# Writing out the hardware loops of a gather stage and of a two-layer block

## Chip, cores and metric

One core of one Trainium2 chip. The metric is the device time of one execution in microseconds; the kernel before has a median of 1151.24 us over 3 runs (1149.43 to 1151.47).

## What is computed

Two transformer blocks on 256 tokens of width 1024, all in float32. The first block has modulated attention (neighbourhood and dilated) and then a product-key layer of experts (PEER); the second block has two layers, each a gated linear attention beside a causal attention. The expert layer is what the middle of the kernel spends its time on; cut to its core:

```python
top_v, top_i = lax.top_k(sc, 16)            # per token, head and half: 16 of 128 keys
best_v, best_j = lax.top_k(cand_v, 16)      # of the 256 sums, the best 16
ids = jnp.take_along_axis(cand_id, best_j, axis=-1)
gates = jax.nn.softmax(best_v, axis=-1)     # 8 heads x 16 = 128 experts a token
ub = jnp.take(u_tab, ib, axis=0)
a = jnp.einsum('td,ted->te', xb, ub)
w = gb * jax.nn.gelu(a, approximate=False)
vb = jnp.take(v_tab, ib, axis=0)
y = jnp.einsum('te,ted->td', w, vb)
```

The second block, for each of its two layers: a norm, one product with w_in into nine parts, chunked linear attention over 64-token chunks, causal attention over 128-token blocks, and a product with w_out added to x.

## The kernel before, in words

The program is written by hand, engine by engine: each of the five engines has one function with its own instruction order, and semaphores tie them together. There is no scheduler; the order on an engine is the order of the code.

**Expert stage.** The 256 tokens are two tiles of 128 partitions; each tile has 128 expert slots, so 256 slots in all, in 32 groups of 8 (GROUP, NG). A slot is one row of u_tab and one of v_tab for each of the 128 tokens. GpSimd gathers both with indirect DMAs (u_rows and v_rows, issued at L769), u one group ahead of v; both land in rings of 16 rows (the first 8 groups use 8 of them). VectorE takes the dot product of each u row with the token (product, L2040), and after a group multiplies the gelu with the gates (weights, L2045). ScalarE computes the gelu (L991) and turns the 8 weights into diagonal matrices (diagonals, L997 and L998). TensorE multiplies each diagonal with its v row into two PSUM banks, two products of 512 columns a slot (peer_group, L1490 waits, L1492 products).

A *piece* is 4 groups. While VectorE takes the products of piece k it also finds the experts of piece k+1, one step between two products (choose, L1957 to L2008): copies, maxima, indices, then the ids. These ids release GpSimd's later gathers.

**Loops of the stage.** VectorE: pieces 0, 1, 4 and 7 are written out, pieces 2 and 3 are one hardware loop of two turns (L2118), pieces 5 and 6 another (L2135). ScalarE has the same division (L1076, L1079). TensorE: groups 0 to 7 are written out with the last steps of the router between them; then a loop over pairs of groups, four turns for tile 0 and seven for tile 1 (L1515); the last two groups are written out. In a loop the waits compare with a register, so each turn computes the values (lines L331, L458, L997, L1490 and the loops' own lines), and steps_done issues a wait of its own (wait_alone, L609) when the chain of steps has a turn:

```python
def steps_done():
    chain.wait()
    if chain.turn is not None:
        wait_alone(dve)
```

chain.loop and chain.end_loop keep the count of VectorE's or ScalarE's own steps across turns.

**Second block.** One function layer(l) on each engine. On SyncE (weights, L706), ScalarE (L1209) and VectorE (L2342) layer 0 stands in a hardware loop of one turn and layer 1 is written out behind it; on TensorE and GpSimd both layers are written out.

Of the kernel before, what the change touches and what calls it, by code (L numbers as in the profile page):

```python
# [28 lines left out]
NT = S // P  # L29
# [16 lines left out]
NG = NT * SLOTS // GROUP  # L46
DEEP = 8
CLOSING = 4
PIECES = NT * PH // 2
# [3 lines left out]
LAYERS = 2  # L53
# [292 lines left out]
def program(nc, x, c, ada_w, ada_b, norm1_g, w_in, na_rpb, out_norm_na_g, out_norm_dil_g, w_out, norm2_g,  # L346
# [4 lines left out]
    with ctx:  # L351
# [233 lines left out]
        def claim(pe, job, l=None):  # L585
            b, n = banks.before(job, l)
            if l is not None or n > 0:
                pe.wait_ge(bank_free[b], n)
            return bank[b]

        def full(ins, job):
            ins.then_inc(bank_full[banks.jobs[job][0]], 1)

        def await_full(eng, job, l=None):
            b, n = banks.before(job, l)
            eng.wait_ge(bank_full[b], n + 1)
            return bank[b]
# [16 lines left out]
        def chunk_dram(w, l, a, b):  # L614
            return w[l, :, a:b].rearrange("(k p) n -> p k n", p=P)
# [16 lines left out]
        def slot512(n):  # L632
            return wring[:, n, :].rearrange("p (k m) -> p k m", k=KD)
# [20 lines left out]
        @block.sync  # L654
        def _(sp):
            occupant = {}
            for n, (w, a, job, place) in enumerate(W1):
                if place in occupant:
                    before = occupant[place]
                    if before[0] == "ada":  # L660
                        sp.wait_ge(ada_summed, before[1] + 1)
                    else:
                        await_full(sp, before)
                occupant[place] = job
                src, k = chunk_dram(w, 0, a, a + 512), 0
                if n < 4:
                    k = KD // 2
                    sp.dma_start(slot512(place)[:, 0:k, :], src[:, 0:k, :]).then_inc(first_half_landed[n], 16)
                sp.dma_start(slot512(place)[:, k:, :], src[:, k:, :]).then_inc(w_landed[place], 16)
                if job == ("first", 1):  # L670
                    for qt in range(NT):
                        await_full(sp, ("O", 1, qt))
                    sp.dma_start(third_queries, chunk_dram(peer_wq, 0, 1024, 1536)).then_inc(queries_landed[2], 16)
            await_full(sp, ("ada", 11))
            sp.wait_ge(rows_ready, 4 * NT)
            sp.dma_start(fourth_queries, chunk_dram(peer_wq, 0, 1536, 2048)).then_inc(queries_landed[3], 16)

            def layer_chunk(n, l):
                dst, s = wring[:, n % 4, :], w_landed[n % 4]
                if n == 3:  # L680
                    sp.dma_start(dst[:, 0:1536].rearrange("p (k m) -> p k m", k=2),
                                 w_uq_2[l].rearrange("(k p) n -> p k n", p=P)).then_inc(s, 16)
                    sp.dma_start(dst[:, 1536:2560], w_ukv_2[l]).then_inc(s, 16)
                elif n == 1:
                    d = dst.rearrange("p (k m) -> p k m", k=KD)
                    sp.dma_start(d[:, :, 0:LR], chunk_dram(w_in_2, l, O_LR, O_LR + LR)).then_inc(s, 16)
                    sp.dma_start(d[:, :, LR:LR + CW], chunk_dram(w_in_2, l, O_C, O_C + CW)).then_inc(s, 16)
                elif n == 0:
                    d, src = dst.rearrange("p (k m) -> p k m", k=KD), chunk_dram(w_in_2, l, 0, 512)
                    sp.dma_start(d[:, :, 0:256], src[:, :, 0:256]).then_inc(half_chunk_landed, 16)  # L690
                    sp.dma_start(d[:, :, 256:512], src[:, :, 256:512]).then_inc(s, 16)
                else:
                    w, a = {2: (w_in_2, O_V), 4: (w_in_2, O_GG), 5: (w_in_2, O_MG),
                            6: (w_out_2, 0), 7: (w_out_2, 512)}[n]
                    sp.dma_start(dst.rearrange("p (k m) -> p k m", k=KD), chunk_dram(w, l, a, a + 512)).then_inc(s, 16)

            sp.wait_ge(u_free, NG * GROUP)
            for n in range(4):  # L700
                if n == 2:
                    await_full(sp, ("peer", NT - 1, 1))
                if n == 3:
                    sp.wait_ge(x_ready, NT + 3)
                layer_chunk(n, 0)
            with sp.Fori(0, LAYERS - 1) as l:  # L706
                for n in range(4, CPL):
                    await_full(sp, LAST2[n - 4], l)
                    layer_chunk(n, l)
                for n in range(4):  # L710
                    await_full(sp, LAST2[n + 4], l)
                    layer_chunk(n, l + 1)
            for n in range(4, CPL):
                await_full(sp, LAST2[n - 4], LAYERS - 1)
                layer_chunk(n, LAYERS - 1)

            sp.wait_ge(x_ready, NT * (3 + LAYERS) - 1)
            sp.dma_start(out[0, 0:P, :], xrow[:, 0, :]).then_inc(out_done, 16)
            sp.wait_ge(last_half_left, 1)
            sp.dma_start(out[0, P:S, 0:512], xrow[:, 1, 0:512]).then_inc(out_done, 16)  # L720
            sp.wait_ge(x_ready, NT * (3 + LAYERS))
            sp.dma_start(out[0, P:S, 512:1024], xrow[:, 1, 512:1024]).then_inc(out_done, 16)
            sp.wait_ge(out_done, 48)
# [126 lines left out]
        def _(act):  # L850
            chain = Chain(act, act_step)
# [221 lines left out]
            piece(0, first=True, early=0)  # L1073
            piece(1, early=1)
            rows_to_psum(1)
            with act.Fori(2, PIECES // NT) as k:  # L1076
                piece(k)
            piece(PIECES // NT, finish=True)
            with act.Fori(PIECES // NT + 1, PIECES - 1) as k:  # L1079
                piece(k)  # L1080
            piece(PIECES - 1, last=True)
            evac_T("zT", 0, [0])
# [123 lines left out]
                    squares([xrow[:, 0, :]], [4], junk)  # L1206
                    evac_T("zT", l + 1, [0])

            with act.Fori(0, LAYERS - 1) as l:  # L1209
                chain.loop(l, 43)  # L1210
                layer(l)
                chain.end_loop(LAYERS - 1)
            layer(LAYERS - 1, last=True)


# [1 line left out]
        def _(pe):  # L1217
# [282 lines left out]
            for t in range(NT):  # L1500

                if t == 0:
                    pe.wait_ge(zeros_set, 1)
                for half in range(2):
                    pb = claim(pe, ("peer", t, half))
                    pe.matmul(pb[:, :], zeros, hrow[:, t, half * 512:(half + 1) * 512], start=True, stop=False,
                              skip_group_check=True)
                if t == 0:
                    for n, jobs in enumerate(late_router()):
                        peer_group(n, n % 2, t)  # L1510
                        for job in jobs:
                            router_step(job)
                    for n in range(len(late_router()), DEEP):
                        peer_group(n, n % 2, t)
                with pe.Fori(max(t * NG // 4, DEEP // 2), (t + 1) * NG // 4 - t) as m:  # L1515
                    for b in range(2):
                        peer_group(m * 2 + b, b, t, m)
                if t == 1:
                    peer_group(NG - 2, 0, t)
                    transpose_tile("zT", 0, 4 * NT, 0)  # L1520
                    peer_group(NG - 1, 1, t, closing=True)
                for half in range(2 if t == 0 else 0):
                    pb = bank[banks.jobs[("peer", t, half)][0]]
                    full(pe.matmul(pb[:, :], zeros, hrow[:, t, half * 512:(half + 1) * 512], start=False, stop=True,
                                   skip_group_check=True), ("peer", t, half))
# [206 lines left out]
        def _(dve):  # L1732
            chain = Chain(dve, dve_step)
# [380 lines left out]
            half = PIECES // NT  # L2114
            await_rows(0)
            piece(0, 0, True, first=True, awaited=[("sc", 0, 2)])
            piece(1, 0, True, awaited=[("sc", 0, 3)] + [("sc", 1, g) for g in range(4)])
            with dve.Fori(2, half) as k:  # L2118
                chain.loop(k - 2, 42)
                piece(k, 0, True)  # L2120
                chain.end_loop(half - 2)
            release_rows(0)
            await_rows(1)

# [7 lines left out]
                    layer_norm(0, 0, None, NT + 2)  # L2132

            piece(half, 1, True, finish=finish_tile_0)
            with dve.Fori(half + 1, PIECES - 1) as k:  # L2135
                chain.loop(k - (half + 1), 42)
                piece(k, 1, True)
                chain.end_loop(half - 2)
            piece(PIECES - 1, NT - 1, False)
            release_rows(1)  # L2140

# [197 lines left out]

                        layer_norm(l + 1, 0, l * 5 + 10, l * NT + 3 * NT + 1)  # L2340

            with dve.Fori(0, LAYERS - 1) as l:  # L2342
                chain.loop(l, 58)
                layer(l)
                chain.end_loop(LAYERS - 1)
            layer(LAYERS - 1, last=True)


# [24 lines left out]
```

## Time and profile before

| | |
|---|---|
| median of 3 runs | 1151.24 us (1149.43 to 1151.47) |
| profiled execution: span from first to last instruction | 1229.3 us; what lies around it is not shown |
| TensorE busy | 1009.4 us, 82% |
| VectorE busy | 638.0 us, 52% |
| GpSimd busy | 534.5 us, 43% |
| ScalarE busy | 274.1 us, 22% |
| read from HBM | 360.08 MB, 294 GB/s over the span |

The page also cuts the span in 40 slices of 30.7 us; each digit is a share in tenths:

```profile
PE   4999999799888519767867857777579999999998
DVE  6447676684754339636737646664443324311532
ACT  4022322112211102111105111110111253313540
PEclk9999999899989859979779868887778999999999
DMA  9997765899999989989999989898989736333300
```

The first slices are the first block's attention and the router, slices 8 to 31 the expert stage with the DMA engines nearly full, the last nine the second block, where TensorE is full and the DMA engines are not. PEclk is the granted TensorE clock in tenths of full speed. The profiled execution is one execution and longer than the runs, so stretches of it are compared with one another first.

### The profile page before, as it was taken

The numbers are of one execution on the slowest core, as the hardware profiler recorded it, in microseconds if no ns is written. First come the engines' busy times: TensorE is split into PE (matmuls) and PEld (weight loads), VectorE is DVE, ScalarE is ACT, GpSimd is POOL, SyncE is SP. The second block draws the span as 40 slices with busy tenths as digits, with TensorE's granted clock in tenths as the row PEclk, the third lists the DMA queues.
The fourth block names the chain that finished last, engine by engine and source line by source line (L and its number), as shares of the span: only waits on it lengthen the run. The fifth ranks groups of instructions, "written<-read, shape, count | busy, mean of one in ns | idle before, by whom it ended". The sixth has DMA issues, their size and how long they took to land.

```text
span 1229.3 us, 11227 instructions
## 1 busy us (share of the span) xinstructions
PE 1009.4 (82%) x3303; PEld 544.6 (44%) x3303; DVE 638.0 (52%) x1482; ACT 274.1 (22%) x741; POOL 534.5 (43%) x589
## 2 busy tenths in 40 slices
PE   4999999799888519767867857777579999999998
PEld 4768557554443204323323323323224645566454
DVE  6447676684754339636737646664443324311532
ACT  4022322112211102111105111110111253313540
POOL 1300003566666757667657667575766001200100
PEclk9999999899989859979779868887778999999999
DMA  9997765899999989989999989898989736333300
GB/s 346 308 371 253 277 212 163 318 366 336 356 365 362 413 340 357 373 334 400 347 353 398 350 347 408 325 413 335 412 342 364 269 137 206 95 111 137 137 1 34
DMA packets 123697, 361.75 MB, mean 294 GB/s; under 512 B 13464, under 2 KB 20256, under 8 KB 123520
## 3 DMA queue, kind: packets, MB, share of 16 engines
q0 software_dynamic: 76000, 276.39, 59.3%
q1 hardware_dynamic: 45008, 82.97, 19.1%
q10 hardware_dynamic: 2640, 1.81, 0.5%
q8 instruction: 22, 0.36, 0.1%
q14 instruction: 27, 0.22, 0.0%
HBM read 360.08 MB, written 1.05 MB: 294 GB/s over the span
## 4 chain that ended last, share of the span: by engine, by line
PE 74%; issue 14%; DVE 5%; another core or an unknown queue 3%; DMA 2%; ACT 2%; POOL 0%; DVEq 0%; POOLq 0%; ACTq 0%
PE bank L1492 36%; PE bank L1536 13%; PE bank L1256 9%; PE bank L1305 2%; PE bank L1246 2%; PE bank L1237 2%; DVE R L1784 1%; PE bank L1574 1%; PE bank L1346 1%; DMA small<-in_c 1%; PE bank L1322 1%; PE bank L1438 1%; PE bank L1417 1%; PE bank L1269 1%
## 5 line engine op out<-in xcount | busy, mean ns | idle before, releaser
L1492 PE MATMUL bank<-wring,R 128*128 128x512 f32 x496 | 238.9, 628 | 54.6 <-issue 53.0
L2040 DVE CUSTOM_DVE_ANT_0 wring<-wring,bank 128x1024 f32<-128x1024 f32 x160 | 194.2, 1218 | 150.2 <-DMA wring<-in_peer_u,ids 108.7
L769 POOL DMA_INDIRECT wring<-in_peer_v,ids x160 | 152.2, 951 | 125.4 <-issue 61.2
L1492 PEld LDWEIGHTS bank<-wring,R 128*128 128x128 f32 x496 | 98.2, 200 | 191.4 <-issue 186.8
L769 POOL DMA_INDIRECT wring<-in_peer_u,ids x160 | 152.9, 956 | 52.0 <-issue 44.2
L1536 PE MATMUL bank<-wring,hT 128*128 128x512 f32 (+1 forms) x384 | 167.4, 588 | 3.0 <-ACT R L1187 2.5
L1492 PE MATMUL bank<-R,modb 128*128 128x512 f32 x192 | 93.8, 635 | 58.3 <-ACT modb L998 38.2
L808 POOL TENSOR_SCALAR small<-small 128x2 f32<-128x2 f32 (+3 forms) x16 | 3.1, 194 | 304.4 <-ACTq L865 160.7
L1536 PEld LDWEIGHTS bank<-wring,hT 128*128 128x128 f32 x384 | 71.1, 190 | 83.8 <-issue 79.6
L1492 PE MATMUL bank<-hT,modb 128*128 128x512 f32 x96 | 63.2, 758 | 50.9 <-issue 49.1
L1492 PEld LDWEIGHTS bank<-R,modb 128*128 128x128 f32 x192 | 38.7, 203 | 111.6 <-issue 72.6
L1256 PE MATMUL bank<-hT,wring 128*128 128x256 f32 x320 | 78.2, 402 | 9.4 <-issue 7.4
L2040 DVE CUSTOM_DVE_ANT_0 R<-R,bank 128x1024 f32<-128x1024 f32 x48 | 58.2, 1218 | 33.2 <-DMA R<-in_peer_u,ids 23.7
L1256 PEld LDWEIGHTS bank<-hT,wring 128*128 128x128 f32 x320 | 63.7, 202 | 21.9 <-issue 10.9
L2040 DVE CUSTOM_DVE_ANT_0 modb<-modb,bank 128x1024 f32<-128x1024 f32 x48 | 57.8, 1216 | 24.4 <-DMA modb<-in_peer_u,ids 22.8
L1492 PE MATMUL bank<-wring,modb 128*128 128x512 f32 x128 | 59.1, 611 | 8.0 <-issue 6.3
L991 ACT ACTIVATE small<-small 128x8 f32<-128x8 f32 x32 | 6.7, 209 | 256.5 <-issue 146.4
L998 ACT ACTIVATE modb<-const,small 128x128 f32<-128x128 f32 x128 | 39.6, 389 | 95.4 <-issue 39.6
L1492 PEld LDWEIGHTS bank<-hT,modb 128*128 128x128 f32 x96 | 21.6, 228 | 88.4 <-issue 88.4
L998 ACT ACTIVATE R<-const,small 128x128 f32<-128x128 f32 x124 | 38.5, 389 | 92.3 <-issue 49.3
L1755 DVE SCALAR_TENSOR_TENSOR modb<-wring,small,modb 128x512 f32<-128x512 f32 x64 | 48.1, 752 | 20.2 <-DMA wring<-in_ada_w 16.4
L769 POOL DMA_INDIRECT R<-in_peer_v,ids x48 | 45.6, 951 | 22.6 <-issue 13.0
(292 smaller groups left out, 1326.4 us busy)
## 6 DMA issues: line engine op xcount, KB each, us to landing
wring<-in_w_in SPq DMA_DIRECT2D x12, 2048.0 KB, 12.1
wring<-in_ada_w SPq DMA_DIRECT2D x8, 2048.0 KB, 13.5
wring<-in_w_out SPq DMA_DIRECT2D x6, 2048.0 KB, 10.4
wring<-in_ada_w SPq DMA_DIRECT2D x8, 1024.0 KB, 14.7
wring<-in_peer_wq SPq DMA_DIRECT2D x2, 2048.0 KB, 7.9
wring<-in_w_in SPq DMA_DIRECT2D x4, 1024.0 KB, 10.6
wring<-in_w_in SPq DMA_DIRECT2D x2, 1792.0 KB, 12.6
wring<-in_peer_u,ids POOLq DMA_INDIRECT x160
```

What stands on the lines that cost most here:

```text
L769: pool.indirect_dma_start(dst, None, table, bass.IndirectOffsetOnAxis(index, 0)).then_inc(landed, 16)
L998: act.activation(diag[b][:, s, :], ident, ACT.Copy, scale=w8[:, b, s:s + 1]).then_inc(diag_ready, 1)
L1237: last = pe.matmul(pb[:, o:o + P], w[:, k, a:a + P], hT[:, k, t * P:(t + 1) * P], start=k == 0, stop=k == KD - 1)
L1246: last = pe.matmul(pb[:, 0:n], hT[:, k, t * P:(t + 1) * P], w[:, k, wcol:wcol + n], start=k == 0, stop=k == KD - 1)
L1256: last = pe.matmul(pb[:, i * S:(i + 1) * S], w[:, k, a:a + P], hT[:, k, :], start=k == 0, stop=k == KD - 1)
L1269: full(pe.matmul(pb[:, :], ones, ada_sum[i % 3], start=True, stop=True), ("ada", i))
L1305: last = pe.matmul(pb[:, :], hT[:, k, t * P:(t + 1) * P], w[:, k, :], start=k == 0, stop=k == KD - 1)
L1322: last = pe.matmul(pbs[odd][:, qt * S:(qt + 1) * S], qkT[rows, qi, qt * P:(qt + 1) * P], qkT[rows, ki_, :], start=True, stop=True)
L1492: last = pe.matmul(pb[half][:, :], diag[b][:, s, :], v_place(n, b, s)[:, half * 512:(half + 1) * 512], start=False, stop=closing and s == ...
L1536: last = pe.matmul(pb[:, 0:n], hT[:, k, t * P:(t + 1) * P], w[:, k, wcol:wcol + n], start=k == 0, stop=k == KD - 1)
L1755: ins = dve.scalar_tensor_tensor(acc, w[:, k, :], csil[:, k:k + 1], before, ALU.mult, ALU.add)
L2040: dve.tensor_tensor_reduce(row, row, h_psum(t), 1.0, 0.0, ALU.mult, ALU.add, a8[:, b, s:s + 1]).then_inc(u_free, 1)
```

## The change

Every hardware loop on TensorE, ScalarE, VectorE and SyncE becomes a Python loop over numbers, so that the bodies stand one after another in the program. Waits then compare with constants, the chain has no turn, and steps_done issues no wait of its own. The order of the instructions that compute stays as it was on every engine. GpSimd's program does not change.

```diff
-            with sp.Fori(0, LAYERS - 1) as l:
+            for l in range(LAYERS - 1):
                 for n in range(4, CPL):
...
-            with act.Fori(2, PIECES // NT) as k:
+            for k in range(2, PIECES // NT):
                 piece(k)
             piece(PIECES // NT, finish=True)
-            with act.Fori(PIECES // NT + 1, PIECES - 1) as k:
+            for k in range(PIECES // NT + 1, PIECES - 1):
                 piece(k)
...
-            with act.Fori(0, LAYERS - 1) as l:
-                chain.loop(l, 43)
+            for l in range(LAYERS - 1):
                 layer(l)
-                chain.end_loop(LAYERS - 1)
...
-                with pe.Fori(max(t * NG // 4, DEEP // 2), (t + 1) * NG // 4 - t) as m:
+                for m in range(max(t * NG // 4, DEEP // 2), (t + 1) * NG // 4 - t):
                     for b in range(2):
                         peer_group(m * 2 + b, b, t, m)
...
-            with dve.Fori(2, half) as k:
-                chain.loop(k - 2, 42)
+            for k in range(2, half):
                 piece(k, 0, True)
-                chain.end_loop(half - 2)
...
-            with dve.Fori(half + 1, PIECES - 1) as k:
-                chain.loop(k - (half + 1), 42)
+            for k in range(half + 1, PIECES - 1):
                 piece(k, 1, True)
-                chain.end_loop(half - 2)
...
-            with dve.Fori(0, LAYERS - 1) as l:
-                chain.loop(l, 58)
+            for l in range(LAYERS - 1):
                 layer(l)
-                chain.end_loop(LAYERS - 1)
```

TensorE at the entry of its first loop, before; wring, R, modb and the rest are the tiles that hold v rows and diagonals, v_landed the semaphores of the gathers:

```order
L1492 MATMUL bank<-wring,R 128x512
L1515 UNCONDITIONAL_BRANCH
L1515 ISA
L1490 ISA [waits v_landed8]
L1492 MATMUL bank<-R,modb 128x512 [waits diag_ready]
L1492 MATMUL bank<-R,modb 128x512
L1490 REGISTER_ALU [waits v_landed9]
L1492 MATMUL bank<-R,modb 128x512 [waits diag_ready]
```

and the same place of the changed program:

```order
L1490 MATMUL bank<-wring,R 128x512
L1490 MATMUL bank<-R,modb 128x512 [waits diag_ready,v_landed8]
L1490 MATMUL bank<-R,modb 128x512
L1490 MATMUL bank<-R,modb 128x512 [waits diag_ready,v_landed9]
L1490 MATMUL bank<-R,modb 128x512
```

The register operations and the branch are gone, and the product itself waits for its row and its diagonal; the products keep their order. (Lines of the changed program are lower by two to eight numbers.)

VectorE at the start of piece 2, before; small holds the dot products, ids the chosen experts:

```order
L2118 UNCONDITIONAL_BRANCH [waits bank_free0,bank_free3,bank_free2,dve_step,bank_free1]
L2118 ISA
L2040 ISA R,small<-R,bank 128x1024 [waits u_landed8]
L2040 ISA small 128x1
L331 ISA
L1957 ISA [waits dve_step]
L1957 COPY R<-R 128x512
L2040 ISA R,small<-R,bank 128x1024 [waits u_landed9]
L2040 ISA small 128x1
L2044 REGISTER_ALU
L2045 ISA [waits gelu_ready]
L2045 TENSOR_TENSOR small<-small,gates 128x8
```

and in the changed program:

```order
L2038 ISA R,small<-R,bank 128x1024 [waits bank_free3,bank_free0,dve_step,bank_free2,u_landed8,bank_free1]
L2038 ISA small 128x1
L1955 COPY R<-R 128x512 [waits dve_step]
L2038 ISA R,small<-R,bank 128x1024 [waits u_landed9]
L2038 ISA small 128x1
L2043 TENSOR_TENSOR small<-small,gates 128x8 [waits gelu_ready]
```

The steps of the search stand between the same products, each wait now on the instruction that needs it.

## Rows read from the trace of the kernel before

**Rows 1.** The page: its head and the end of the chain of waits by line.
```profile
span 1229.3 us, 11227 instructions
...
PE bank L1492 36%; PE bank L1536 13%; PE bank L1256 9%; PE bank L1305 2%; PE bank L1246 2%; PE bank L1237 2%; DVE R L1784 1%; PE bank L1574 1%; PE bank L1346 1%; DMA small<-in_c 1%; PE bank L1322 1%; PE bank L1438 1%; PE bank L1417 1%; PE bank L1269 1%
```

**Rows 2.** Windows: stretch, us, busy (x) of PE, PEld, DVE, ACT, POOL; clock, DMA share, GB/s.
```profile
237.00:953.00 716.00, 537.79 (x1205) 238.79 (x1203) 406.61 (x963) 124.15 (x334) 470.26 (x495) 0.85 0.94 362
953.00:1229.30 276.30, 266.05 (x1138) 152.71 (x1138) 87.06 (x198) 93.42 (x275) 21.03 (x32) 1.00 0.37 125
...
420.00:440.00 20.00, 0.00 (x0) 0.00 (x0) 4.04 (x12) 0.00 (x0) 15.13 (x17) 0.59 1.03 412
```

**Rows 3.** Timeline of GpSimd: start, us, instruction, count, idle before it and its end.
```profile
417.82 0.94 POOL L769 DMA_INDIRECT R<-in_peer_v,ids  x1 [0.30 <-issue]
...
436.49 0.94 POOL L769 DMA_INDIRECT R<-in_peer_u,ids  x1 [0.30 <-issue]
```

**Rows 4.** Timeline of VectorE, a step of the search in piece 2.
```profile
438.57 0.69 DVE L1960 TENSOR_TENSOR R<-R 128x512 f32<-128x512 f32 x1 [6.36 <-issue]
```

**Rows 5.** Sequencer rows by line: count, ns least/median/most, first and last start.
```profile
L331 DVEq ALU_OP  x80: 40/40/45, 400.6 to 854.2; - x80
L609 DVEq EVENT_SEMAPHORE  x100: 21/21/2552, 239.8 to 1194.0; - x100
L2045 DVEq FUSED_REGOPS  x16: 57/61/75, 400.5 to 833.1; - x16
L2118 DVEq COMPARE_BRANCH  x2: 50/59/68, 486.7 to 578.3; - x2
L1490 PEldq ALU_OP  x154: 32/32/42, 457.3 to 926.5; - x154
L1515 PEldq COMPARE_BRANCH  x11: 76/208/235, 479.1 to 929.4; - x11
```

**Rows 6.** Timeline of ScalarE in layers 0 and 1, and of VectorE behind layer 0.
```profile
990.16 0.38 ACT L1094 ACTIVATE R<-bank 128x256 bf16<-128x256 f32 x1 [5.63 <-PE bank L1536]
1122.37 0.38 ACT L1094 ACTIVATE R<-bank 128x256 bf16<-128x256 f32 x1 [5.63 <-PE bank L1536]
1098.06 1.28 DVE L2111 SCALAR_TENSOR_TENSOR hrow<-xrow,small,gains 128x1024 f32<-128x1024 f32 x1 [2.55 <-POOLq L814]
```

**Rows 7.** Timeline of VectorE: first products of pieces 1, 2, 4, 5, 7; a turn's end.
```profile
303.04 1.22 DVE L2040 CUSTOM_DVE_ANT_0 wring<-wring,bank 128x1024 f32<-128x1024 f32 x1 [1.41 <-DMA wring<-in_peer_u,ids]
397.60 1.22 DVE L2040 CUSTOM_DVE_ANT_0 R<-R,bank 128x1024 f32<-128x1024 f32 x1 [1.90 <-DMA R<-in_peer_u,ids]
580.75 1.22 DVE L2040 CUSTOM_DVE_ANT_0 R<-R,bank 128x1024 f32<-128x1024 f32 x1 [1.40 <-issue]
672.54 1.22 DVE L2040 CUSTOM_DVE_ANT_0 R<-R,bank 128x1024 f32<-128x1024 f32 x1
856.73 1.22 DVE L2040 CUSTOM_DVE_ANT_0 R<-R,bank 128x1024 f32<-128x1024 f32 x1 [1.28 <-DMA R<-in_peer_u,ids]
...
486.64 1.22 DVE L2040 CUSTOM_DVE_ANT_0 wring<-wring,bank 128x1024 f32<-128x1024 f32 x1
487.78 1.22 DVE L2040 CUSTOM_DVE_ANT_0 wring<-wring,bank 128x1024 f32<-128x1024 f32 x1
```

**Rows 8.** Timeline of TensorE's weight loads at two turns' ends, and of ScalarE.
```profile
485.90 0.19 PEld L1492 LDWEIGHTS bank<-wring,R 128*128 128x128 f32 x1 [0.24 <-issue]
486.33 0.19 PEld L1492 LDWEIGHTS bank<-R,modb 128*128 128x128 f32 x1 [0.24 <-issue]
...
522.38 0.50 PEld L1492 LDWEIGHTS bank<-R,modb 128*128 128x128 f32 x2 [8.34 <-issue]
521.93 0.98 ACT L998 ACTIVATE modb<-const,small 128x128 f32<-128x128 f32 x3 [11.08 <-remote]
```

**Rows 9.** The page: DMA queues of instructions, packets, MB, share of 16 engines.
```profile
q8 instruction: 22, 0.36, 0.1%
q14 instruction: 27, 0.22, 0.0%
```

## The prediction

> **What bounds the kernel now.** I read the windows first, then the page's slices, then single engines. The three windows cut the profiled execution [rows 1] into the front (237.0 us), the expert stage (716.0 us) and the second block (276.3 us) [rows 2]. The change touches nothing in the front. In the expert stage the DMA share is 0.94 over all and 1.03 in a dense stretch, at 412 GB/s, in which no matrix product runs at all; VectorE is busy for 406.6 us of the 716.0, ScalarE for 124.2, TensorE for 537.8 (part of it at the lower clock: 0.85 granted on the mean). In the second block TensorE is busy for 266.1 us of 276.3 at a granted 1.00, and the DMA share is 0.37 [rows 2]. So the stage with the loops is set by the row gathers, the block behind it by TensorE. The chain of waits names TensorE's L1492 with 36% [rows 1]; a busy TensorE that waits for rows looks the same there, so I trust the windows more.
>
> How fast can the gathers go? GpSimd issues one every 1.245 us when nothing holds it (sixteen issues in a row, the first at 417.82, the last at 436.49: 18.67 / 15; 0.94 us busy, 0.30 us between) [rows 3]. There are 512 of them, so 512 x 1.245 = 637.4 us is the stage's floor by this row; the profiled stage has 716.0, that is 78.6 us more.
>
> The median of the runs is 1151.24 us and the profiled span 1229.3 us, 78.1 us more; the profile shows no time around the span. If front and second block take in an ordinary run what they take here, the stage has 1151.24 - 237.0 - 276.3 = 637.9 us. That is the floor just worked out, within 0.5 us. I conclude (an inference, no row shows an ordinary run) that the long idle times of the profiled stage, such as the 6.36 us in which VectorE stands between steps of its own top-16 search with no cause named [rows 4], are mostly absent where the clock is taken, and that gathers follow one another all the time there. Engines that only consume rows then have slack, and what they save is not seen.
>
> **The change part by part.** All sums are against the profiled span, and I carry the difference over to the median.
>
> *Second block, loops of one turn (ScalarE, VectorE, SyncE).* Removed: one register move, one register operation, one compare-and-branch on each engine; three rows of at most the 59 ns of an expert loop's branch [rows 5], so under 0.18 us on each engine. Here the trace of before holds the whole experiment, since layer 0 stands in the loop and layer 1 is already written out. ScalarE's squares of tile 1 start at 990.16 in layer 0 and at 1122.37 in layer 1, each 5.63 us after the instruction before, each released by the same line of TensorE [rows 6]: the same instruction, the same wait to the hundredth. So a register-run layer is not slower inside than a written-out one. The branch at the loop's end lies ahead of VectorE's first instruction of layer 1, which is idle 2.55 us for GpSimd's inverse root [rows 6]. Taken as 0. If that cover were gone, under 0.2 us.
>
> *VectorE, two loops of two turns each in the expert stage.* Removed, and counted with all rows of the lines (a few of L609 lie elsewhere): 80 x 40 ns of L331, 100 x 21 ns of L609 (the stand-alone waits of steps_done, not issued once the chain has no turn), 16 x 61 ns of L2045, and 42 more register rows, which I take at the same 61 ns: 3.2 + 2.1 + 1.0 + 2.6 = 8.9 us [rows 5]. They run on the sequencer beside products of 1.22 us. Across the turn from k=2 to k=3 (its branch begins at 486.7) the products start at 486.64 and 487.78, the 1.14 us of a dense sequence [rows 7]. The bounds: 8.9 us gained if every row were exposed, 0 if all are hidden. The nearest row decides for hidden: the first loop's two turns reach from 397.60 to 580.75, 91.6 us each, the second's from 672.54 to 856.73, 92.1 us each; the piece before them and the one between them, written out already, take 94.56 us (from 303.04) and 91.79 us (from 580.75) [rows 7]. A written-out piece is no shorter. Taken as 0; what covers it is that VectorE is idle for 309 us of the stage [rows 2].
>
> *TensorE, eleven turns of two groups.* Removed: 154 x 32 ns of L1490, 11 branches of 208 ns of L1515, and 55 more register rows at the same 32 ns: 4.9 + 2.3 + 1.8 = 9.0 us of sequencer time [rows 5]. The weight loads on either side of a turn's end start at 485.90 and 486.33, with the same 0.24 us between them as everywhere around: the branch is not seen [rows 8]. After the change each product waits itself for its row and its diagonal, so nothing new is queued behind a wait. Taken as 0, bounds 9.0 us gained and 0.
>
> *ScalarE, two loops of two turns.* Register rows of the same kinds. ScalarE is busy for 124.2 us of 716.0 [rows 2], so they are covered many times over. Taken as 0; what they cost uncovered is bounded by VectorE's 8.9 us, as there are about as many.
>
> *Instructions added.* Nine more bodies of TensorE's loop, two of VectorE's and two of ScalarE's stand in the program. TensorE's body is two groups of 8 rows, each row in two products of 512 columns; the weight loads 0.43 us apart [rows 8] are two for one product, so about 2 x 8 x 2 x 2 = 64 products and as many loads, 128; the order shows about 140 and 80 rows for the other two. So 9 x 128 + 2 x 140 + 2 x 80, about 1590 instructions. The instruction queues fetched 0.58 MB for 11227 instructions, 52 bytes each [rows 1, 9], hence some 0.08 MB more, of the stage's 362 GB/s 0.2 us [rows 2]. What it costs in latency no row prices alone: nothing, if fetched ahead as the written-out pieces of before are, or a wait like the longest without a named cause, below.
>
> The sum: 0 in the second block less up to 0.2 us at its loops' ends, 0 in the stage: a span of 1229.1 us, which is **1151.0 us** on the runs' scale.
>
> **A rule weighed against the trace.** The rows first: the turn's end on TensorE and on VectorE shows no pause [rows 7, 8]. The Trainium skill, Runtime: NRT & Kernel Launch, section Instruction fetch mechanics, says that prefetch is sequential and that a taken branch to a target outside the two pages held makes the engine fetch before it goes on; it gives this as a reason for unrolling. By that rule the change would gain, and the trace does not show it at these turns.
>
> **The rivals.**
> - *Faster: the register work is on the path.* Should VectorE, not the gathers, end last in ordinary runs, its 8.9 us come off: **1142.3 us**. For it: VectorE does stand for 6.36 us in its own search [rows 4], and where that happens the weights, the diagonals and so TensorE come late. Against it: VectorE is busy for 406.6 us, 64% of the 637.9 us, and the written-out pieces are no shorter. It decides from the point where VectorE needs over 2 x 1.245 = 2.49 us for a slot. Chance 0.12.
> - *Faster: taken branches stall.* At one turn's end TensorE waited 8.34 us with no releaser named [rows 8], though the diagonal it needs was begun by ScalarE only at 521.93, after 11.08 us of idling [rows 8]. If that wait were the branch's, and happened once in ordinary runs, its removal gives 1151.2 - 8.3 = **1142.9 us**. This is what the rule above from the Trainium skill, Runtime: NRT & Kernel Launch, would make of it. Chance 0.06.
> - *Slower: the longer code is fetched late.* 0.08 MB are about five packets more of the 16 KB kind (q8: 22 packets for 0.36 MB) [rows 9], through engines with a share near 1. The place is the written-out pairs of TensorE, which GpSimd's v gathers wait for. The ring holds 16 rows of each table, 16 x 2.49 = 39.8 us ahead; a stall decides from the point where with its lag it eats that up. One exposed stall of the longest kind without a cause, 8.34 us, makes **1159.6 us**. Against it: the written-out pieces fetch all their code in the same stage, and are not slower. Chance 0.14.
> - That the loops remain is excluded by the order of the changed program, which has no branch in these places.
>
> **How the numbers follow.** The forecast has 0.68, the rivals 0.12, 0.06 and 0.14. What a measurement of this kernel can tell from no change is about 0.2%, 2.3 us. Of the forecast's 0.68 I put 0.04 beyond that bound as faster and 0.02 as slower, since a stage full of gathers can shift a little when the timing around it does. Faster: 0.12 + 0.06 + 0.04 = 0.22; slower: 0.14 + 0.02 = 0.16; same: 0.62. The range takes the forecast whole and the nearer part of either rival: partial exposure of the 8.9 us down to 1145, part of a late fetch up to 1157.
>
> **What the changed profile would show.** Right: register and branch rows gone from L331, L997, L1490 and the loop lines; the pieces of VectorE again 90 to 95 us apart; 132.2 us between the layers; the second block 276 us; a stage whose dense stretches have 1.245 us per gather. The profiled span itself may move by more than the runs, since its long idle times are not those of the runs. Wrong: a stage whose gathers come at less than 1.245 us, a piece shorter by over 2 us in its dense part, or idle times before TensorE's L1492 that stand where a page of instructions lands.

## The result, and the profile after

The changed kernel takes 1153.12 us in the median of 20 runs (1152.18 to 1155.94), the kernel before 1151.26 us (1149.43 to 1152.97): a ratio of 1.0018 (95%: 1.0012 to 1.0024), 2.1 us slower by the ratio and 1.9 by the medians. The forecast was no change, 1151.0 us; 1153.12 lies within its range of 1145 to 1157, but the kernel did get slower.

The page of the changed kernel, its head and its instruction queues:

```profile
span 1152.6 us, 10797 instructions
...
q8 instruction: 27, 0.44, 0.2%
q14 instruction: 29, 0.24, 0.1%
```

430 executed instructions are gone, and 0.10 MB more of code is fetched (0.68 MB against the 0.58 MB of [rows 9]). The span is 77 us under the 1229.3 us of [rows 1]. This execution took 1154.41 us, so 1.8 us lie around the span. The windows of its expert stage (columns as in [rows 2]):

```profile
420.00:440.00 20.00, 16.03 (x32) 6.42 (x32) 10.21 (x20) 2.66 (x9) 15.13 (x17) 0.91 1.03 414
300.00:850.00 550.00, 448.71 (x944) 187.71 (x943) 351.22 (x816) 102.28 (x281) 417.19 (x437) 0.91 1.03 412
```

Here the DMA share is 1.03 over 550 us, not only in one dense stretch. The pieces of VectorE, by their first products:

```profile
541.74 1.22 DVE L2038 CUSTOM_DVE_ANT_0 R<-R,bank 128x1024 f32<-128x1024 f32 x1 [1.41 <-DMA R<-in_peer_u,ids]
...
623.99 1.22 DVE L2038 CUSTOM_DVE_ANT_0 R<-R,bank 128x1024 f32<-128x1024 f32 x1 [0.17 <-DMA R<-in_peer_u,ids]
...
706.24 1.22 DVE L2038 CUSTOM_DVE_ANT_0 R<-R,bank 128x1024 f32<-128x1024 f32 x1 [1.39 <-DMA R<-in_peer_u,ids]
```

They are 82.25 us apart, where [rows 7] had 91 to 95 us. The first comparison, however, has to be with another profile of the kernel before, and that is the first experiment.

### The profile page after: what moved, and what is told of

Read it like the earlier page. It is cut to its first block, busy times and chain, and to the rows that moved or that the text cites. A ratio compares the mean times of both kernels' runs of the same rounds, so it can differ in the third digit from the quotient of the medians.

```text
span 1152.6 us, 10797 instructions
## 1 busy us (share of the span) xinstructions
PE 1005.3 (87%) x3303; PEld 542.2 (47%) x3303; DVE 642.2 (56%) x1482; ACT 273.1 (24%) x741; POOL 538.1 (47%) x589
## 4 chain that ended last, share of the span: by engine, by line
PE 48%; DMA 19%; POOL 15%; issue 8%; DVE 8%; ACT 2%; POOLq 0%; DVEq 0%; ACTq 0%
PE bank L1534 14%; PE bank L1490 11%; POOL wring L769 8%; PE bank L1254 8%; DMA wring<-in_peer_u,ids 7%; DMA R<-in_peer_u,ids 5%; DMA wring<-in_peer_v,ids 4%; POOL R L769 3%; PE bank L1303 2%; PE bank L1244 2%; POOL modb L769 2%; PE bank L1235 2%; DVE R L1782 2%; DVE wring L2038 1%; DMA last_row<-in_peer_v,ids 1%
## 5 line engine op out<-in xcount | busy, mean ns | idle before, releaser
L1490 PE MATMUL bank<-wring,R 128*128 128x512 f32 x496 | 245.7, 651 | 52.4 <-ACT R L998 44.1
L769 POOL DMA_INDIRECT wring<-in_peer_v,ids x160 | 154.9, 968 | 55.4 <-issue 41.3
L1490 PE MATMUL bank<-R,modb 128*128 128x512 f32 x192 | 106.9, 720 | 39.4 <-ACT modb L998 39.4
L1490 PEld LDWEIGHTS bank<-R,modb 128*128 128x128 f32 x192 | 43.6, 233 | 102.7 <-issue 102.7
L1254 PE MATMUL bank<-hT,wring 128*128 128x256 f32 x320 | 73.8, 391 | 2.3 <-DVE hT L1803 2.3
L769 POOL DMA_INDIRECT R<-in_peer_u,ids x48 | 46.6, 971 | 14.6 <-issue 11.6
L769 POOL DMA_INDIRECT modb<-in_peer_u,ids x48 | 45.6, 951 | 14.6 <-issue 11.9
```

What stands on the lines that cost most here:

```text
L769: pool.indirect_dma_start(dst, None, table, bass.IndirectOffsetOnAxis(index, 0)).then_inc(landed, 16)
L1254: last = pe.matmul(pb[:, i * S:(i + 1) * S], w[:, k, a:a + P], hT[:, k, :], start=k == 0, stop=k == KD - 1)
L1490: last = pe.matmul(pb[half][:, :], diag[b][:, s, :], v_place(n, b, s)[:, half * 512:(half + 1) * 512], start=False, stop=closing and s == ...
```

## Experiments

The theories: **A**, an activation-table load that moved onto the path in layer 0; **B**, the written-out expert stage; **C**, the layer loops of VectorE and SyncE; **D**, the fetch of the longer code. (e1's expectation has an A and a B of its own.) Each run is compared with the kernel before on the same chip; "us" beside a ratio is the ratio's share of that kernel's time. "Layer distance" is the time from ScalarE's squares of tile 1 (L1094) in layer 0 to the same instruction in layer 1.

### The kernel before once more (e1)

> The kernel before, unchanged: a null comparison, and a second profiled execution of it. Theory A (the 78 us that the first profiled execution was longer than its runs belong to that one execution): ratio 1.000 within 0.0006, and a profiled span near 1149.5 us, with the expert stage at 1.245 us per gather. Theory B (recording a profile disturbs a program with hardware loops every time): the ratio is the same, but the profiled span is again above 1200 us.

Measured: 1148.54 us (the kernel before on the same chip 1148.82 us), ratio 0.9995 (0.9986 to 1.0004), and a span of 1147.9 us. So the 78 us were of that one execution. Its windows are as dense as those of the changed kernel:

```profile
300.00:850.00 550.00, 443.56 (x928) 182.36 (x926) 350.85 (x810) 100.75 (x276) 415.75 (x441) 0.93 1.03 412
```

This profile serves as "before" from here on. Where ScalarE stands ahead of and in layer 0:

```profile
883.77 1.28 ACT L864 ACT_TABLE_LOAD   x1 [0.17 <-ACT hrow L864]
886.36 1.06 ACT L864 ACTIVATE R<-xrow 128x1024 bf16<-128x1024 f32 x1 [1.31 <-DVE xrow L2100]
...
908.79 0.38 ACT L1094 ACTIVATE R<-bank 128x256 bf16<-128x256 f32 x1 [5.63 <-PE bank L1536]
...
917.65 0.84 ACT L1122 ACTIVATE modb<-bank,small 128x256 f32<-128x256 f32 x2 [0.53 <-PE bank L1566]
918.52 0.63 ACT L1125 ACTIVATE modb<-modb 128x512 f32<-128x512 f32 x1
919.17 1.28 ACT L1126 ACT_TABLE_LOAD   x1
...
1040.99 0.38 ACT L1094 ACTIVATE R<-bank 128x256 bf16<-128x256 f32 x1 [5.63 <-PE bank L1536]
```

and the same place of the changed kernel:

```profile
912.45 0.38 ACT L1094 ACTIVATE R<-bank 128x256 bf16<-128x256 f32 x1 [5.63 <-PE bank L1534]
...
921.31 0.84 ACT L1122 ACTIVATE modb<-bank,small 128x256 f32<-128x256 f32 x2 [0.52 <-PE bank L1564]
922.17 1.28 ACT L1125 ACT_TABLE_LOAD   x1
923.47 0.63 ACT L1125 ACTIVATE modb<-modb 128x512 f32<-128x512 f32 x1
924.11 1.28 ACT L1126 ACT_TABLE_LOAD   x1
...
1045.73 0.38 ACT L1094 ACTIVATE R<-bank 128x256 bf16<-128x256 f32 x1 [5.63 <-PE bank L1534]
```

L1122, L1125 and L1126 are the gate's Abs, Exp and Ln. ACT_TABLE_LOAD loads the activation table of a function; the rows show it ahead of Exp and of Ln where the function before was another. Before, a table is loaded at 883.77, where ScalarE enters the layer loop and must wait for x until 886.36 anyway; none stands ahead of L1125, so it is the table of Exp. After, that load stands at 922.17, between Abs and Exp. The distance of the layers was 1040.99 - 908.79 = 132.20 us and is 1045.73 - 912.45 = 133.28 us: 1.08 us of the load's 1.28 are paid. Two repeats of the changed kernel (e5, e10, below) have 133.28 and 133.27. The Trainium skill, ScalarE activation tables: per-element evaluation and per-set limits, section Table sets in the compiler and the runtime, says that the table loads are placed block by block; the rows agree if the loop's body is such a block: with the loop its first table is loaded at the entry, and written out the load stands ahead of the function that needs it.

How it reaches the end is seen on VectorE and TensorE of the changed kernel, first VectorE:

```profile
926.14 0.88 DVE L2176 TENSOR_SCALAR modb<-bank,small 128x256 f32<-128x256 f32 x2 [8.72 <-ACT modb L1126]
927.05 0.69 DVE L2179 TENSOR_TENSOR modb<-modb 128x512 f32<-128x512 f32 x1
```

then TensorE, which wants the PSUM bank that L2179 gives back:

```profile
925.54 1.45 PE L1572 MATMUL bank<-wring,R 128*128 128x384 f32 x4
927.80 1.12 PE L1576 MATMUL bank<-wring,R 128*128 128x512 f32 x2 [0.81 <-DVE modb L2179]
928.76 1.45 PE L1572 MATMUL bank<-wring,R 128*128 128x384 f32 x4
```

and TensorE of e1 at the same three instructions:

```profile
921.88 1.45 PE L1574 MATMUL bank<-wring,R 128*128 128x384 f32 x4
923.17 1.02 PE L1578 MATMUL bank<-wring,R 128*128 128x512 f32 x2
924.03 1.45 PE L1574 MATMUL bank<-wring,R 128*128 128x384 f32 x4
```

From first to third: 3.22 us after, 2.15 us before, 1.07 us more. TensorE, without a wait at this place before, now waits for the bank of the gate's logits. The delay reaches the end of the program: from the squares at 908.79 to the last instruction it is 239.1 us in e1, and 240.2 us in the changed kernel.

### ScalarE's layer loop alone, both ways (e2, e3)

e2 is the changed kernel with this put back, e3 the kernel before with it taken out:

```diff
-            for l in range(LAYERS - 1):
+            with act.Fori(0, LAYERS - 1) as l:
+                chain.loop(l, 43)
                 layer(l)
+                chain.end_loop(LAYERS - 1)
```

> The changed kernel, ScalarE's layer loop alone put back. Theory A (the added time is one activation-table load of 1.28 us that stood at the entry of ScalarE's layer loop, under a wait, and now stands between the gate's Abs and Exp in layer 0): the load is back at the loop's entry, layer distance 132.2 us, about 1.07 us under the changed kernel, so 1152.05 us or a ratio of 1.0007 to the kernel before. Theory B (the added time comes from the written-out expert stage, its longer code or its changed timing): no change against the changed kernel, ratio 1.0018.

> The kernel before, ScalarE's layer loop alone written out. Theory A (moved table load): the load stands at the gate's Exp in layer 0, layer distance 133.3 us, +1.07 us, ratio 1.0009. Theory B (expert stage): ratio 1.0000.

Measured: e2 1.0008 (0.9997 to 1.0018), e3 1.0009 (0.9999 to 1.0019). The layers are 132.20 us apart in e2, 133.27 us in e3, with the load of L1125 back at the loop's entry in e2 and at the gate in e3. By the distances A is shown. The times agree, but neither settles it alone: e2's interval reaches both no change and B's 1.0018, e3's reaches no change.

### The load put off the path without a loop (e5, e6, e10, e11)

e5 and e10 are the changed kernel; e6 and e11 have one line more ahead of ScalarE's layer 0, an Exp of one column that nobody reads:

```diff
+            act.activation(col(250), eps, ACT.Exp)
             for l in range(LAYERS - 1):
                 layer(l)
```

> The changed kernel itself, unchanged, timed again beside the other experiments. Theory A with a rest: ratio 1.0018 again, 1.07 us of it the moved table load, some 0.8 us from elsewhere. Theory A alone (the moved table load is all of it, the rest belonged to the comparison it came from): ratio 1.0009.

> The changed kernel with one Exp of a single column put in ahead of ScalarE's layer 0, whose result nobody reads, where ScalarE waits for x anyway. Theory A: the compiler puts the table load in front of that Exp, none in front of the gate's Exp in layer 0, layer distance 132.2 us, and the time falls by 1.07 us against the changed kernel of the same call (ratio to the kernel before 1.0000 to 1.0008). Theory B (the written-out loops themselves cost the time): no change against the changed kernel, ratio 1.0009 to 1.0018.

> The changed kernel itself once more, beside the next one: theory A 1.0009, with a rest of 0.7 us 1.0015.

> The changed kernel with the early Exp of one column once more: theory A 0.0009 under the changed kernel of this call; 1.0000 to the kernel before without a rest, 1.0006 with it.

Measured: e5 1.0013 (1.0004 to 1.0022), e6 1.0005 (0.9996 to 1.0014); e10 1.0008 (0.9998 to 1.0018), e11 0.9996 (0.9986 to 1.0005). Within each pair the line gains 0.0008 and 0.0012, 0.9 and 1.4 us (by the medians 0.4 and 1.2); the intervals within a pair overlap, so here too the rows are the firmer evidence. ScalarE of e6:

```profile
887.17 1.28 ACT L1209 ACT_TABLE_LOAD   x1
888.47 0.20 ACT L1209 ACTIVATE small<-small 128x1 f32<-128x1 f32 x1
889.83 1.06 ACT L864 ACTIVATE R<-xrow 128x1024 bf16<-128x1024 f32 x1 [1.16 <-DVE xrow L2099]
...
921.09 0.63 ACT L1125 ACTIVATE modb<-modb 128x512 f32<-128x512 f32 x1
921.74 1.28 ACT L1126 ACT_TABLE_LOAD   x1
```

The load is again under the wait for x, the layers are 132.20 us apart in e6 and in e11, and every loop is still written out. From layer 0's squares to the last instruction, the four profiles with the load at the gate (the changed kernel, e3, e5, e10) take 240.1 to 240.2 us, and the eleven others without added loads (the profile of [rows 6], e1, e2, e4, e6, e7, e8, e11 to e14) 239.0 to 239.5 us, ten of them at most 239.1: the moved load costs about 1 us at the end, and writing out the loops by itself costs nothing in the second block. With this line the change costs nothing that these runs can tell; it is no faster than the kernel before either.

### Two more loads in the same place (e9)

```diff
+                if not last:
+                    act.activation(col(250), eps, ACT.Silu)
                 chain.wait()
                 gt = gtmp.rearrange("p a b -> p (a b)")
                 chain.link(act.activation(gt, gt, ACT.Exp, scale=-1.0))
+                if not last:
+                    act.activation(col(250), eps, ACT.Silu)
```

> The changed kernel with two Silu of one column put into layer 0's gate, one ahead of Exp and one ahead of Ln, so that two more activation tables are loaded there. Theory A (a load in this place is on the path and paid in full): 2 x (1.28 + 0.2) = 2.9 us over the changed kernel, layer distance 136.2 us, ratio to the kernel before 1.0038 to 1.0044. Rival (the place has slack, the time comes from elsewhere): under 1 us over the changed kernel.

Measured: 1154.76 us, ratio 1.0042 (1.0026 to 1.0059), 4.7 us over e10's 1150.07. The ratio fits, but the layers are 137.96 us apart, 4.68 us more than in the changed kernel and not 2.9. TensorE of e9:

```profile
926.69 1.13 PE L1580 MATMUL bank<-wring,R 128*128 128x512 f32 x2 [3.81 <-DVE modb L2183]
927.65 2.73 PE L1576 MATMUL bank<-wring,R 128*128 128x384 f32 x4
930.17 1.49 PE L1580 MATMUL bank<-wring,R 128*128 128x512 f32 x2
```

and its windows:

```profile
922.00:926.00 4.00, 0.89 (x3) 0.19 (x1) 0.93 (x3) 3.91 (x10) 0.00 (x0) 1.00 0.00 0
926.00:930.00 4.00, 3.31 (x6) 1.80 (x7) 2.67 (x5) 3.78 (x17) 0.00 (x0) 0.71 0.00 0
930.00:935.00 5.00, 5.00 (x12) 2.16 (x11) 1.90 (x3) 4.91 (x14) 0.00 (x0) 0.89 0.00 0
```

TensorE now stands for 3.81 us instead of 0.81, 3.00 us more, as two loads and two small operations make. Behind it the granted clock falls from 1.00 to 0.71 and 0.89 in these windows, so part of each runs at the lower level of 1.2 GHz, and the next two groups take 2.73 and 1.49 us where the changed kernel takes 1.45 and 1.02. Counted by starts, from the end of the wait to the next L1538 at 931.50, that is 4.81 us against 3.11, 1.70 us more, and 3.00 + 1.70 is the 4.7 us. Here a wait on TensorE is paid a second time by the clock; behind the 0.81 us of the change the window shows 1.00:

```profile
928.00:932.00 4.00, 4.00 (x11) 2.00 (x11) 1.82 (x4) 3.82 (x14) 0.00 (x0) 1.00 0.00 0
```

### The other loops alone (e4, e14, e7)

e4 and e14 have the edits of the change on TensorE, ScalarE and VectorE in the expert stage and no others; e7 has those of VectorE's and SyncE's layer loops and no others.

> The kernel before, only the loops of the expert stage written out on TensorE, ScalarE and VectorE; the one-turn layer loops stay. Theory A (moved table load is all of it): ratio 1.0000, layer distance 132.2 us. Theory A with a rest of 0.8 us from the expert stage: ratio 1.0007. Theory B (all from the expert stage): ratio 1.0018.

> The kernel before with the loops of the expert stage alone written out, once more: without a rest 1.0000, with the rest that the comparisons so far leave (0.5 us) 1.0004.

> The kernel before, the one-turn layer loops of VectorE and SyncE alone written out. Theory A alone: ratio 1.0000, layer distance 132.2 us. Theory C (what is left over beside the table load comes from these two loops): ratio 1.0007.

Measured: e4 1.0001 (0.9992 to 1.0010), e14 1.0008 (0.9999 to 1.0017), e7 1.0002 (0.9993 to 1.0011); the layers are 132.2 us apart in all three. C is not seen. B as the whole cause falls: 1.0018 lies outside of e4 and, narrowly, of e14, and 1.08 us of the time lie in the second block by the rows. What the written-out expert stage does cost is small. Five comparisons have it without the moved load: e2, e4, e6, e11 and e14 with 1.0008, 1.0001, 1.0005, 0.9996 and 1.0008, on the mean 1.0004, 0.4 us (e2, e6 and e11 have VectorE's and SyncE's layer loops written out too). None of the five tells that from nothing. With the load's 1.08 us that makes 1.5 us, and the three comparisons of the changed kernel (1.0018, 1.0013, 1.0008) have 1.0013 on the mean, 1.5 us: their 0.9 to 2.1 us are taken as scatter around it.

The profiles say the same of the stage alone. From GpSimd's first gather to SyncE's first weights of the second block it takes 653.9 to 654.8 us in the three with hardware loops there and no extra code (e1, e3, e7) and 653.1 to 659.1 us in the nine with the stage written out, on the mean 654.2 and 655.6 us. That points to a small cost, but the two groups overlap. The longest, 659.1 us, is that of the changed kernel's own profile, in which GpSimd waited 6.77 us for TensorE at the stage's start (3.02 us in e1).

### Code fetched in the expert stage (e8, e12, e13)

The kernel before, with semaphore increments on SyncE, which has nothing else to do from 202 us until the weights of the second block:

```diff
+            for n in range(1, NG):
+                sp.wait_ge(u_free, n * GROUP)
+                for _ in range(320):
+                    wait_alone(sp)
             sp.wait_ge(u_free, NG * GROUP)
```

(100 in e12, 46 in e13, in place of 320.)

> The kernel before, with 9920 semaphore increments (31 x 320, of a semaphore nobody waits on) put on SyncE, which stands idle through the expert stage: they fetch about 0.63 MB of code in the stage, seven times what the change adds, and nothing waits for them. Theory D (the rest of some 0.7 us is the fetch of the longer code in a stage full of transfers, 0.09 MB more): about +5 us, ratio 1.004. If fetches only take their share of bandwidth: 0.63 MB at 412 GB/s, +1.5 us, ratio 1.0013. If they cost nothing: 1.0000.

> The kernel before with 3100 increments on SyncE (31 x 100) in the expert stage, about 0.20 MB of code. Linear price (44.2 us for 9920): +13.8 us, ratio 1.012. With a point from which it decides (the rows land later and later behind the fetches, and nothing waits until the ring's lead is used up): under 2 us, ratio 1.000 to 1.0017.

> The same with 1426 increments (31 x 46), 0.09 MB, as much code as the change adds to the stage. Linear price: +6.4 us, ratio 1.0055. With a point from which it decides: 0 to 0.7 us, ratio 1.0000 to 1.0006, which is what the written-out expert stage may cost.

Measured: e8 1.0384 (1.0366 to 1.0402), 44 us; e12 1.0082 (1.0068 to 1.0095), 9.4 us; e13 1.0014 (1.0003 to 1.0025), 1.6 us. The expectations of e8 and e12 missed, and e13 lies above its second one, though its interval reaches into it: the price is much higher than the bandwidth makes (the 0.20 MB of e12 are 0.5 us at 412 GB/s), and it is neither in proportion nor nothing below a point: from e13 to e8 seven times the code costs some 27 times as much, by the middle values. Median time from issue to landing of the u rows in R (x48), in e1, e13, e12 and e8:

```profile
R<-in_peer_u,ids POOLq DMA_INDIRECT x48, 15.2
```

```profile
R<-in_peer_u,ids POOLq DMA_INDIRECT x48, 13.1
```

```profile
R<-in_peer_u,ids POOLq DMA_INDIRECT x48, 19.7
```

```profile
R<-in_peer_u,ids POOLq DMA_INDIRECT x48, 36.2
```

In e12 and e8 the rows land later; in e13 they do not (without extra code the profiles have 11.3 to 15.2 us). In e8 that is near the ring's lead of 39.8 us, and its windows show what follows:

```profile
300.00:600.00 300.00, 235.70 (x508) 97.48 (x506) 186.04 (x454) 49.14 (x136) 224.81 (x238) 0.93 1.03 410
600.00:850.00 250.00, 187.07 (x359) 73.39 (x359) 146.70 (x325) 48.07 (x128) 171.74 (x182) 0.89 1.00 387
```

Up to 600 us the gathers still go out at full speed, 238 POOL instructions in 300 us; then GpSimd waits for free rows and the rate falls to 387 GB/s. In e12 GpSimd waits longer than in e1 only at the last three gathers, all of v rows. The last u gather goes out at 841.53, 632.11 us after the first gather, as in e1 (842.30, 632.20), yet SyncE's first weights of the second block, which need the last u rows taken, 663.92 us after it, 654.77 in e1 (issues at 873.34 and 864.87):

```profile
873.34 0.37 SPq L690 DMA_DIRECT2D wring<-in_w_in  x1
```

```profile
864.87 0.37 SPq L690 DMA_DIRECT2D wring<-in_w_in  x1
```

That is 9.2 us, the whole of e12's 9.4. SyncE is not late by its own work: in e8 the last u product waits for its row, and the weights go out at 907.92, as it ends:

```profile
906.66 1.22 DVE L2044 CUSTOM_DVE_ANT_0 wring<-wring,bank 128x1024 f32<-128x1024 f32 x1 [1.30 <-DMA wring<-in_peer_u,ids]
```

The same growing delay is in e1, on its chain of waits (start, us):

```profile
294.34 7.39 DMA wring<-in_peer_u,ids
...
807.50 20.37 DMA R<-in_peer_u,ids
...
842.30 21.29 DMA wring<-in_peer_u,ids
```

A row takes 7.4 us to land early in the stage and 21.3 us at its end: the DMA engines move rows more slowly than GpSimd issues them, so what else goes through them in the stage can put off the end.

Why the extra increments of e12 cost some 19 times the bandwidth's share of their code is not shown. The records of single packets give a direction. A code packet of 8 KB on the queue that the increments filled (q14: 27 packets in e1, 106 in e8) takes 0.31 us, a row's packet of 4 KB 0.16 us; both are some 26 GB/s, a sixteenth of 412. If all packets of that queue go through one and the same of the 16 engines, it has 25 us more to do in e8 (79 packets more), 7.9 us in e12 (25) and 3.5 us in e13 (11), an estimate to set beside the measured 44, 9.4 and 1.6 us. The size fits, the proportion does not, and the records name no engine. Nor was the other reading tried: each increment is also executed, not only fetched, and no run has the increments without their code, in a loop. So what the runs show is the price of extra instructions on an idle engine in this stage; that it is the price of their fetch (D) is argued. Likewise that the 0.4 us above are the fetch: e13 has about the change's own amount of code, but the change's is mostly on q8, and costs 1.6 us (0.3 to 2.9).

## Why the prediction was wrong, point by point

- **ScalarE, the step that failed.** The part on the second block's loops of one turn counts "one register move, one register operation, one compare-and-branch on each engine", takes them as 0 and allows under 0.2 us of gain. On ScalarE the loop's entry also carried a table load, a term that the sum does not have. The identity of layers 0 and 1 [rows 6] was read rightly, but not for what was asked: layer 1 comes from another Exp (L1199), so its table is already there, while a written-out layer 0 comes from the expert stage. Layer 0 in the loop and layer 1 outside it being equal says nothing of layer 0 outside it. In place of the 0 the runs show 1.08 us, half of the first comparison's 2.1. The other half is in part scatter: the three comparisons have 1.5 us on the mean, and the 0.4 us beyond the load are not told from nothing.
- **VectorE's and SyncE's layer loops** at 0: right as far as e7 can tell (1.0002, layers 132.2 us apart).
- **Register work and branches of the expert stage hidden:** right. 422 fewer instructions brought no gain in e4 or e14. The branch rule of the Trainium skill, Runtime: NRT & Kernel Launch, section Instruction fetch mechanics, that was weighed there, speaks of targets outside the two pages held. Removing these branches gains nothing, but the rule is not tested by that: nine bodies of TensorE's loop and the four others together fetched 0.10 MB more, so a body of TensorE has at most 11 KB, and no row shows that a branch left the pages held.
- **Instructions added:** 0.08 MB forecast, 0.10 fetched. The 52 bytes an instruction divided the fetched code by instructions executed, and a loop's body is fetched less often than it is executed; the changed kernel has 0.68 MB for 10797, 63 bytes each, and 1590 of these are 0.10 MB. The price of 0.2 us by bandwidth is too low as a rule if e12's price is one of code; for the change itself the runs have 0.4 us with its sign not settled. The same section of the Trainium skill calls the cost of a page's end mostly hidden. That is said of the engine that fetches, and nothing on SyncE speaks against it: in e8 it still waits for VectorE between its increments, 96 us in all. The time of e8 and e12 was lost on the gathers.
- **What bounds the stage.** That the profiled execution's extra 78 us were not of the runs is confirmed (e1). That GpSimd's 1.245 us per gather sets the stage was close in its number (637.4 us forecast, 643.4 us from first to last gather in e1) and wrong in its reason: 64 gathers of 524288 bytes are 33.55 MB a piece, and in 82.25 us that is 408 GB/s, the rate of the DMA engines in the windows; at GpSimd's pace a piece would take 79.7 us. The slack that was argued for the engines that consume rows fits e4 and e14; for DMA there is next to none.
- **The signs to look for.** Right: register rows gone, dense gathers as before. Wrong: pieces 82.25 us apart, not 90 to 95, and 133.28 us between the layers, not 132.2. The three signs that were named for "wrong" do not appear against e1, whose pieces are 82.1 and 82.3 us apart; the distance of the layers was the one that told.
- **The rivals.** The two faster ones did not come. The slower one had the sign, but its size and reason are not borne out: no stall of 8.34 us shows in the times, and the written-out expert stage costs 0.4 us where it can be told at all. The only cause that the rows show, the table load, was on no list, since only the engines' register rows were compared and not the rows that a compiler adds.

## What to carry to other kernels

Before a loop on ScalarE is written out, list the activation-table loads of both programs and look where each one that moved now stands: a load costs 1.28 us wherever it is, and nothing if a wait covers it; an operation of one column ahead of that wait puts it back. Equality of a looped and a written-out body is evidence only if both are entered in the same state. In a stage in which the DMA engines are full, extra instructions are not free even on an engine on which nobody waits; here they cost far more than the bandwidth that their code takes.

## What the runs showed that was not expected

- 9920 semaphore increments on an engine that nobody waits for cost 44 us, 3100 cost 9.4 us.
- TensorE's granted clock, 1.00 in the second block [rows 2], fell to 0.71 over the four microseconds that follow a wait of 3.81 us (e9), and not behind one of 0.81 us.
- The rows of the gathers land 7 us after their issue early in the stage and 21 us after it at its end, while GpSimd goes on issuing one each 1.24 to 1.25 us (e1: 144 or 145 POOL instructions in each 180 us from 300 to 840).
